# A hybrid attention encoder layer on one core: normalised rows made anew from x in the last stage, and another order of work at the front

**Profiler page.** One profiled execution on the slowest core, in us unless ns is written; L12 is line 12 of the kernel. 1 busy time (PEld: TensorE's weight loads), 2 busy tenths in 40 slices (PEclk: granted clock), 3 DMA queues, 4 the chain that ended last, 5 costly groups with the idle time before them and its releaser, 6 DMA issues.

```text
span 2796.3 us, 36592 instructions
## 1 busy us (share of the span) xinstructions
PE 2745.5 (98%) x12771; PEld 2295.3 (82%) x12771; DVE 1498.7 (54%) x1558; ACT 1174.3 (42%) x1373; POOL 161.1 (6%) x182
## 2 busy tenths in 40 slices
PE   6999999999999999999999999999999999999997
PEld 5878899988888888888888888888888888888886
DVE  7575457654545464545455545444444454645546
ACT  4344445533433443344344444444444434533332
POOL 4441001100000000000000000000000000000000
PEclk9999999999999999999999999999999999999998
DMA  6777644476666666666666666666666666666664
GB/s 195 203 229 214 195 132 128 148 204 180 187 179 193 176 200 191 180 188 177 195 177 196 190 194 187 195 190 187 198 190 192 190 188 195 204 211 211 212 206 153
DMA packets 275546, 528.46 MB, mean 189 GB/s; under 512 B 17481, under 2 KB 34741, under 8 KB 275428
## 3 DMA queue, kind: packets, MB, share of 16 engines
q1 hardware_dynamic: 268176, 506.79, 60.0%
q0 software_dynamic: 5664, 18.00, 2.6%
q10 hardware_dynamic: 1592, 2.18, 0.2%
HBM read 518.44 MB, written 8.46 MB: 188 GB/s over the span
## 4 chain that ended last, share of the span: by engine, by line
PE 95%; DVE 2%; DMA 2%; issue 0%; ACT 0%; POOL 0%; SPq 0%; DVEq 0%; ACTq 0%
PE acc L473 30%; PE acc L475 30%; PE acc L474 30%; DMA w_raw<-in_w_in 1%; DVE w_lo L908 1%; PE bank L562 1%; PE bank L612 1%; PE bank L596 1%; DMA x_sb<-in_x 0%; PE bank L580 0%; DVE resid L1287 0%; PE bank L554 0%; PE bank L602 0%; PE bank L663 0%; ACT w_hi L719 0%
## 5 line engine op out<-in xcount | busy, mean ns | idle before, releaser
L908 DVE TENSOR_TENSOR w_lo<-w_raw,w_hi 128x1024 fp32r<-128x1024 f32 (+2 forms) x992 | 1191.9, 1210 | 1128.5 <-ACT w_hi L719 1124.5
L719 ACT ACTIVATE w_hi<-w_raw 128x1024 fp32r<-128x1024 f32 (+2 forms) x992 | 1008.7, 1026 | 1159.5 <-PE acc L475 1102.4
L473 PE MATMUL acc<-w_hi,oper_hi 128*128 128x512 f32 (+1 forms) x3328 | 1298.9, 390 | 13.3 <-DVE w_lo L908 9.3
L475 PE MATMUL acc<-w_hi,oper_lo 128*128 128x512 f32 (+1 forms) x3328 | 1286.3, 387 | 0.0
L474 PE MATMUL acc<-w_lo,oper_hi 128*128 128x512 f32 (+1 forms) x3328 | 1284.8, 386 | 0.0
L473 PEld LDWEIGHTS acc<-w_hi,oper_hi 128*128 128x128 f32 x3328 | 626.3, 188 | 138.1 <-DVE w_lo L908 8.2
L475 PEld LDWEIGHTS acc<-w_hi,oper_lo 128*128 128x128 f32 x3328 | 626.1, 188 | 126.9
L474 PEld LDWEIGHTS acc<-w_lo,oper_hi 128*128 128x128 f32 x3328 | 626.8, 188 | 121.7
L473 PE MATMUL acc<-w_hi,am_hi 128*128 128x512 f32 x256 | 99.6, 389 | 0.0
L474 PE MATMUL acc<-w_lo,am_hi 128*128 128x512 f32 x256 | 99.6, 389 | 0.0
L475 PE MATMUL acc<-w_hi,am_lo 128*128 128x512 f32 x256 | 99.6, 389 | 0.0
(11 more groups left out here) (204 smaller groups left out, 1277.8 us busy)
## 6 DMA issues: line engine op xcount, KB each, us to landing
w_raw<-in_w_in SPq DMA_DIRECT2D x672, 512.0 KB, 3.8
w_raw<-in_w_out SPq DMA_DIRECT2D x128, 512.0 KB, 3.7
w_raw<-in_w_o_mla SPq DMA_DIRECT2D x64, 512.0 KB, 3.6
w_raw<-in_w_o_dswa SPq DMA_DIRECT2D x32, 512.0 KB, 3.7
w_raw<-in_w_q_b SPq DMA_DIRECT2D x32, 384.0 KB, 3.5
w_raw<-in_w_in SPq DMA_DIRECT2D x32, 288.0 KB, 3.5
w_raw<-in_w_kv_b SPq DMA_DIRECT2D x32, 256.0 KB, 2.8
x_sb<-in_x SPq DMA_DIRECT2D x4, 1024.0 KB, 9.1
```

The costliest lines, as they stand in the source:

```text
L473: pe.matmul(y, hi[:, k, tok(t)], wh, start=first, stop=False)
L475: ins = pe.matmul(y, lo[:, k, tok(t)], wh, start=False, stop=last)
L719: act.activation(w_hi[:, n % RING, 0:w], w_raw[:, n % RING, 0:w], ACT.Copy).then_inc(w_hi_ready, 1)
L908: dve.tensor_tensor(w_lo[:, n % RING, 0:w], w_raw[:, n % RING, 0:w], w_hi[:, n % RING, 0:w].bitcast(F32), ALU.subtract).then_inc(w_lo_read ...
```

**Timings so far.**

| | before |
|---|---|
| times | 2793.18 / 2796.23 / 2797.00 us |
| profiled execution: its time; its span | 2798.13 us; 2796.3 us |
| TensorE busy | 2745.5 us (98%) |
| VectorE, ScalarE, GpSimd busy | 1498.7, 1174.3, 161.1 us |
| read, written | 518.44, 8.46 MB |
| mean rate over the span | 188 GB/s |
| chain that ended last | PE 95%, DVE 2%, DMA 2% |

**Reference program.**

```python
D_MODEL, SEQ = 4096, 256                     # x (1, 256, 4096) float32
h = layer_norm(x, emb_ln_g, emb_ln_b)        # rows minus mean, over sqrt(var + 1e-5), times g, plus b
proj = h @ w_in[0]                           # 4096 columns in; split into 9 parts:
q_a, kv_a, dq, dk, dv, g_mla, g_dswa, r_mla, r_dswa = jnp.split(proj, IN_OFFSETS, axis=-1)
a = mla_attention(q_a, kv_a, q_a_norm_g[0], w_q_b[0], kv_a_norm_g[0], w_kv_b[0])
y_mla = (a * jax.nn.silu(g_mla)) @ w_o_mla[0]
b = dilated_mixture(dq, dk, dv, rel_bias)
y_dswa = (b * jax.nn.silu(g_dswa)) @ w_o_dswa[0]
merged = jax.nn.sigmoid(r_mla) * y_mla + jax.nn.sigmoid(r_dswa) * y_dswa
out = merged @ w_out[0]
h = layer_norm(DEEPNORM_ALPHA * h + out, ln_g[0], ln_b[0])   # h is wanted again here
```

**Change tried.** x arrives in eight parts instead of four, and is normalised in steps of 2, 2, 4, 8, 8, 8 tiles of 128 columns instead of four of 8. In the first chunk the eight matmuls of a slot that need no low part of h are issued first, then the transposes ahead, then the four with the low part. Twelve identity matmuls are issued when the seventh part of x has arrived. `keep_h` and its loads and stores are gone; the row statistics are kept in `row_stats`, and in the last stage each block of x is loaded again with gain and offset rows, and VectorE makes h from it (`rows_again`).

```diff
-XPARTS = 4
+XPARTS = D // CW
+Z_CUTS = (0, 2, 4, 8, 16, 24, 32)
+WARM = 12
...
-VECTOR_STEPS = {"mla": 3, "dswa": 36, "out": 4}
+VECTOR_STEPS = {"mla": 3, "dswa": 36, "out": 8}
...
             def hT_pair(b):                                  # tensor
-                pe.wait_ge(z_ready, TT * (b // 4) + TT)
+                pe.wait_ge(z_ready, TT * (z_piece_of(2 * b + 1) + 1))
...
-            def before_hT(j):
+            def first_product(j, c):
                 if j == 0:
-                    for b in range(3):
-                        hT_pair(b)
-                elif j + 2 < KT // 2:
-                    hT_pair(j + 2)
-                pe.wait_ge(hT_lo, 2 * j + 2)
+                    hT_pair(0)
+                    hT_pair(1)
+                pe.wait_ge(hT_hi, 2 * j + 2)
+                pe.wait_ge(w_lo_ready, j + 1)
...
+                for a in range(2):
+                    for t in range(TT):
+                        y, k = acc[0][:, t, :], 2 * j + a
+                        pe.matmul(y, oper_hi[:, k, tok(t)], wh[a], start=k == 0, stop=False)
+                        pe.matmul(y, oper_hi[:, k, tok(t)], wl[a], start=False, stop=False)
+                if j + 2 < KT // 2:
+                    hT_pair(j + 2)
+                pe.wait_ge(hT_lo, 2 * j + 2)
+                for a in range(2):
+                    for t in range(TT):
+                        y, k = acc[0][:, t, :], 2 * j + a
+                        ins = pe.matmul(y, oper_lo[:, k, tok(t)], wh[a], start=False, stop=k == KT - 1)
+                ins.then_inc(slot_done, 1)
...
+            pe.wait_ge(x_loaded[XPARTS - 2], 16)
+            for n in range(WARM):
+                pe.matmul(bC[:, 0:P], ident[:, :], ident[:, :], start=True, stop=True)
...
+            split_hi(SECTIONS[0], None, chunk_ahead(0, 0), 0)      # scalar
             root(1)
-            for n in range(AHEAD):
-                split_hi(SECTIONS[0], None, chunk_ahead(0, n), n)
-            for b in range(AHEAD):
-                hT_pair(b)
+            split_hi(SECTIONS[0], None, chunk_ahead(0, 1), 1)
+            hT_pair(0)
+            hT_pair(1)
+            split_hi(SECTIONS[0], None, chunk_ahead(0, 2), 2)
+            hT_pair(2)
...
+                    if c.side == "yd_last" and j in (8, 10):        # vector
+                        rows_again(None, 0, (j - 8) // 2)
+                elif c.side[:3] == "fin" and j in (8, 10):
+                    rows_again(i, int(c.side[3]) + 1, (j - 8) // 2)
...
+            def rows_again(i, block0, t):
...
+                y = resid[:, t, cols]
+                steps.done(dve.scalar_tensor_tensor(out=y, in0=y, scalar=row_stats[:, t:t + 1], in1=g,
+                                                    op0=ALU.subtract, op1=ALU.mult))
+                steps.wait()
+                ins = dve.scalar_tensor_tensor(out=y, in0=y, scalar=row_stats[:, TT + t:TT + t + 1], in1=b,
+                                               op0=ALU.mult, op1=ALU.add)
...
             z_block(0)
+            z_block(1)
+            dve.tensor_copy(row_stats[:, 0:TT], stat[:, 4:6])
+            dve.tensor_copy(row_stats[:, TT:2 * TT], stat[:, 6:8])
             split_lo(SECTIONS[0], None, chunk_ahead(0, 0), 0)
             hT_pair(0)
-            z_block(1)
+            z_block(2)
             split_lo(SECTIONS[0], None, chunk_ahead(0, 1), 1)
             hT_pair(1)
+            z_block(3)
             split_lo(SECTIONS[0], None, chunk_ahead(0, 2), 2)
             hT_pair(2)
...
-            def keep_h(n):                                    # gpsimd
...
-                pool.dma_start(h_kept[n], x_sb[:, :, cols]).then_inc(h_stored, 16)
...
             for n in range(D // CW):
                 cols = slice(n * CW, (n + 1) * CW)
                 pool.wait_ge(slot_done, first + (KT // 2) * n)
-                pool.dma_start(resid[:, :, cols], h_kept[n]).then_inc(h_again[n % 2], 16)
+                if n >= 2:
+                    pool.wait_ge(h_done, n - 1)
+                pool.dma_start(resid[:, :, cols], x_rows[:, :, cols]).then_inc(x_again[n % 2], 16)
+                for row, vec in enumerate((emb_g, emb_b)):
+                    pool.dma_start(emb_rows[n % 2][:, row, :], vec[cols].rearrange("(a n) -> a n", a=1).broadcast_to([P, CW])
+                                   ).then_inc(emb_loaded[n % 2], 16)
```

More of the change, by code:

```diff
@@ L223, with z_piece_of @@
 ROWS = ROWS_LO + 3
+def z_piece_of(k):
+    return [n for n, end in enumerate(Z_CUTS[1:]) if k < end][0]
 def bias_dmas(head):
@@ L240, in program @@
     group_c = nc.inline_tensor(np.repeat(np.eye(NG, dtype=np.float32), GH, axis=1), name="group_const").ap()
-    h_kept = nc.dram_tensor("h_kept", (D // CW, P, TT, CW), F32).ap()
     bias_rows_d = nc.dram_tensor("bias_rows", (NG * GH, PITCH), F32).ap()
@@ L276, in program @@
         h_val = sb("h_val", R_C, [P, 4, SEQ])
-        emb_rows = [sb(f"emb_rows{n}", R_C + (4 + 8 * n) * K, [P, 2, CW]) for n in range(2)]
         gm_sb = sb("gm_sb", R_C, [P, TT, MLA_W])
@@ L309, in program @@
         wgt = sb("wgt", o + 3168, [P, NG, TT * QUAD])
-        TAIL = o + 3296
+        row_stats = sb("row_stats", o + 3296, [P, 2 * TT])
+        TAIL = o + 3328
         vecs = sb("vecs", TAIL, [NV, P])
@@ L340, in program @@
         shift_rows = sb("shift_rows", TAIL + 2 * K, [ROWS, SEQ], F32R)
+        emb_rows = [sb(f"emb_rows{n}", TAIL + (4 + 4 * n) * K, [P, 2, CW]) for n in range(2)]
         assert TAIL + 12 * K <= nc.sbuf_usable_end, (TAIL + 12 * K, nc.sbuf_usable_end)
@@ L375, in program @@
         bias_loaded = [sem(f"bias_loaded{n}") for n in range(2)]
-        (r_sig, merged, mT_ps, mTA_ready, mTB_ready, m_hi, m_lo, h_done, h_stored, ln_zeroed, ln_raw_loaded, ln_hi, ln_lo,
+        (r_sig, merged, mT_ps, mTA_ready, mTB_ready, m_hi, m_lo, h_done, ln_zeroed, ln_raw_loaded, ln_hi, ln_lo,
          shift_ready, shift_ps, shift_rows_ready, offsets_ps, y_done, stored) = (
-            sem(n) for n in ("r_sig", "merged", "mT_ps", "mTA_ready", "mTB_ready", "m_hi", "m_lo", "h_done", "h_stored",
+            sem(n) for n in ("r_sig", "merged", "mT_ps", "mTA_ready", "mTB_ready", "m_hi", "m_lo", "h_done",
                              "ln_zeroed", "ln_raw_loaded", "ln_hi", "ln_lo", "shift_ready", "shift_ps", "shift_rows_ready",
                              "offsets_ps", "y_done", "stored"))
-        emb_loaded, h_again, ln_g_loaded = ([sem(f"{name}{n}") for n in range(2)] for name in ("emb_loaded", "h_again", "ln_g_loaded"))
+        emb_loaded, x_again, ln_g_loaded = ([sem(f"{name}{n}") for n in range(2)] for name in ("emb_loaded", "x_again", "ln_g_loaded"))
         x_rows = x[0].rearrange("(p t) d -> p t d", t=TT)
@@ L488, in hT_pair @@
                 ins.then_inc(hT_ps, 1)
-            def before_hT(j):
+            def first_product(j, c):
                 if j == 0:
-                    for b in range(3):
-                        hT_pair(b)
-                elif j + 2 < KT // 2:
+                    hT_pair(0)
+                    hT_pair(1)
+                pe.wait_ge(hT_hi, 2 * j + 2)
+                pe.wait_ge(w_lo_ready, j + 1)
+                wh, wl = ([w[:, j % RING, a * CW:(a + 1) * CW] for a in range(2)] for w in (w_hi, w_lo))
+                for a in range(2):
[4 more added lines that the diff above has]
+                if j + 2 < KT // 2:
                     hT_pair(j + 2)
                 pe.wait_ge(hT_lo, 2 * j + 2)
+                for a in range(2):
[3 more added lines that the diff above has]
+                ins.then_inc(slot_done, 1)
             def bias_rows():
@@ L675, in _ @@
                                 pe.wait_ge(gains_ready, 1)
-                            before_hT(j)
+                            first_product(j, c)
+                            continue
                         if s.name == "unit0" and j == 0:
@@ L824, in side @@
                     k = int(c.side[2])
-                    if k == 2:
-                        act.wait_ge(h_stored, 16 * (D // CW))
                     act.activation(gm_sb[:, :, k * CW:(k + 1) * CW], acc[(s.chunk0 + ci - 1) % 2][:, :, :],
@@ L930, in aggregate @@
                 steps.wait()
+                dve.tensor_scalar(stat[:, 0:2], pair[:, :, 1], 1.0, LN_EPS, ALU.mult, ALU.add).then_inc(var_ready, 1)
                 dve.tensor_copy(stat[:, 4:6], pair[:, :, 0])
-                dve.tensor_scalar(stat[:, 0:2], pair[:, :, 1], 1.0, LN_EPS, ALU.mult, ALU.add).then_inc(var_ready, 1)
             def hT_pair(b):
@@ L1057, in side @@
                     if j in (1, 4):
-                        z_block(2 if j == 1 else 3)
+                        z_block(4 if j == 1 else 5)
                     if 0 < j and j + 2 < KT // 2:
@@ L1168, in side @@
                     dve.tensor_tensor(lo, ln_raw[ROWS_LO:ROWS, cols], lo.bitcast(F32), ALU.subtract).then_inc(ln_lo, 1)
+            def rows_again(i, block0, t):
+                cols = bass.ds(i * (2 * CW) + block0 * CW, CW) if i is not None else slice(block0 * CW, (block0 + 1) * CW)
```

(27 more changed lines are left out.)

**Effect.** The kernel needs nearly the same time, 0.43% less.

| | before | changed |
|---|---|---|
| median (lowest to highest), 5 executions each | 2797.0 us (2793.18 to 2800.01) | 2784.98 us (2783.21 to 2785.64) |
| ratio to before, with 95% interval | | 0.9957 (0.9943 to 0.997) |
| profiled execution: time; span | 2798.13; 2796.3 us | 2785.53; 2783.7 us |

The change takes 12.0 us off.

What follows compares the result with a forecast made beforehand. The prediction took TensorE, busy for 98% of the span, to bound the kernel. From 2796.2 us it took 5 us at the front and 12 us in the stretch of `keep_h`, giving 2779 us, with a range of 2772 to 2788.

Steps and rivals of the forecast that it cites:

- 5 us at the front: Kernel start to 38.55 us: earlier statistics, smaller first step, high parts first and identity matmuls together gain 5 us.
- 12 us in the stretch where `keep_h` ran: From 73 to 230 us: without `keep_h`, 12 of the 13.9 us of idle time and slow clock come back.
- The mechanism: 73 to 230 us: stalls wait for weight loads and `w_lo`, delayed by `keep_h`'s transfers, about 1 MB per block, and GpSimd passes.
- Finer parts of x end the statistics 1.5 us earlier: Statistics from 12.89 to 17.8 us: only two of the last eight follow the last arrival, about 1.5 us earlier.
- A smaller first step takes 1 us from the first transpose: First normalising step shrinks to a quarter, taking about another 1 us from the wait ending at 21.56 us.
- Identity matmuls save 1 us: First 12 transposes take 2.82 us, later ones 0.44 per four; identity matmuls ahead may save 1 us.
- Leading with the high parts hides most of the waits: Slots starting at 25.92 and 38.55 us: high parts first hide most of the 1.54 and 1.58 us GpSimd waits.
- the cap: At the front VectorE stays nearly full and limits the gain, counted as 5 us.
- The last stage cost TensorE nothing: Last stage: four more VectorE passes and 0.5 MB more per block cost TensorE nothing, VectorE 54% busy, DMA at 0.66.
- The feared way to the other side: Reloads stall the weight ring some 2.5 us in each of eight blocks, over 20 us, ending at 2802; slower chance 0.03.

**Why the time fell by 12 us and not by 17.**

The forecast was 2779 us in a range of 2772 to 2788, from 5 us at the front and 12 us in the stretch where `keep_h` ran. Measured were 2784.98 us. The direction and the place of the gain were right, both sizes were off, and a third term was missing. The two sizes missed in opposite ways, so their sum, 17.9 us against 17, is close by luck; the missing term is what separates 12 us from 17.

**The main cause of the gain** is that `keep_h`, the GpSimd routine that finished h in eight blocks and stored it, is gone from 85 to 230 us, while h is made anew in the last stage. With that part of the change alone the kernel took 2781.8 us, 15 us under before. From the bias-row matmuls, which close the front at 84 us, to the first product of the MLA stage 16.1 us less pass. TensorE's idle time of 9.3 us from 73 to 230 us fell to nothing, and the mean clocks of 0.66 behind the stalls became 1.00. The forecast found 13.9 us there, 9.3 of idle time and 4.6 of slow clock, and counted 12 of them. It was too careful by 4 us: all of it came back, and some 2 us more, which the runs do not split further.

**The mechanism was right as far as it went.** The forecast blamed the transfers and the GpSimd passes of `keep_h` together, and did not weigh them. Each alone is nearly harmless: before with only the transfers took 2782.88 us, with only the GpSimd passes 2782.47 us. Together they cost about 15. The transfers made the 288 KB weight loads land in 4.4 us instead of 3.0; the passes stretched VectorE's low parts of the weights from at most 1,228 to 2,346 ns. From 90 to 230 us TensorE lost 0.4 us to the one, 0.2 us to the other and 9.3 us to both. The Trainium skill, "SBUF — State Buffer", section "SBUF: two separate sides", calls the ports that VectorE and GpSimd share an exclusive lock, which an operation of VectorE with two inputs in SBUF and a GpSimd operation hold in turn for a whole instruction. By that rule the stretching is a wait for at most one GpSimd pass, and the trace agrees: the longest low part is 1,118 ns over 1,228, and the shortest of those GpSimd passes takes 1,260 ns.

**The front was over-counted: 1.8 us measured, 5 forecast.** Three of its four steps gave nothing.
- "Finer parts of x end the statistics 1.5 us earlier": they ended at 18.0 us against 17.8. The forecast took the arrival of x as given. In eight loads of 512 KB the last part was complete at 16.70 us, in four of 1 MB at 15.30; in the other kernels of the study it was 16.74 and 16.98 us with eight loads and 15.66 to 15.96 with four. VectorE kept up with the data and had two passes left behind the last arrival instead of four, which that delay used up. Why the finer loads are slower (363 instead of 396 GB/s from 5 to 12.6 us) was not tested.
- "A smaller first step takes 1 us from the first transpose": it came at 21.04 instead of 21.56 us, half of that, and later waits swallowed it.
- "Identity matmuls save 1 us": they did speed up the first slot, but without them the work behind the front started 0.9 us sooner.
- "Leading with the high parts hides most of the waits": this is the part that held. In both kernels TensorE waits for the same low part of GpSimd until 38.5 us; in the changed one eight matmuls of 0.23 us, 1.9 us in all, are done before it. That accounts for the whole gain. With the identity matmuls left out the wait is gone and the front gains 2.7 us. The forecast had named VectorE as the cap, which was busy for 17.16 of the 18.5 us from 20 to 38.5 us, and still counted 5 us.

**The missing term was +5.5 us.** TensorE stops for 3.35 us behind the last turn of the loop over the MLA units and then has a mean clock of 0.66 for 5 us. From the first to the last product with `qa_hi` 155.4 us pass instead of 149.9. The front brings it: with the changed front alone the kernel gained 2 us early, had the stop, and took 2798.4 us, no less than before (ratio 1.0001, 0.999 to 1.0012). What brings the stop is not the front's order or timing but the twelve identity matmuls, which are 48 instructions in the trace, 24 weight loads and 24 matmuls, ahead of the loop. Without them the changed kernel took 2779.86 us and had no stop. Twelve matmuls of 8 columns, put into an idle moment of the kernel with the new last stage alone, brought the stop and took it from 2781.8 to 2787.45 us. So instructions added ahead of the loop are shown to be the cause. That they act by moving the place of the loop's end in TensorE's program is the likeliest reading, since in this last pair they ran 480 us before the stop and did not delay the front.

The next step, that TensorE waits for its own code at the new place, was not shown directly. In the changed kernel one transfer of the instruction queue q8 falls into the stop; the transfers from 492 to 493 us are

```profile
q8 instruction: 1, 0.02, 7.9%
```

that is one packet of 0.02 MB. In each of the three kernels with the stop such a packet starts 0.5 to 0.7 us after TensorE has stopped and is through 1.4 us before it goes on. But the five kernels without the stop show it too, 1.3 to 1.8 us behind the start of the same last transposes where the three have 1.2 to 1.4 (before at 509.9 us), with TensorE running on. Over the whole kernel the five have 68 packets on this queue and the three 67; the profile does not name the engine that it serves. The Trainium skill, "Runtime: NRT & Kernel Launch", section "Instruction fetch mechanics", says that engines fetch code in blocks of 16 KiB, and that a taken branch out of the fetched blocks costs a fetch. The size of the packets agrees (1.11 MB in 68); the stop, though, stands behind the turn on which the loop is left, not behind a branch back.

**The last stage cost TensorE nothing**, as forecast: from the first `sig_m` (the first gate behind the loop) to the end the two kernels are 12.6 us apart throughout, though VectorE makes four more passes per block there. The feared way to the other side, reloads that stall the weight ring in every block, did not come: from 2340 to 2760 us TensorE has no wait.

What stays open: how the late loads and the slow low parts share the spare time of the ring, since leaving out one of them also moves the other in time; why x arrives later in eight loads; and at which distances from a block's end the stop begins and ends, as only one length, twelve matmuls, was tried, in two kernels.

**What to carry to other kernels.**

Two side jobs that are each harmless can together use up a ring's spare time, so measure them apart and together before blaming one. Finer loads help only if they do not arrive later: here the last of eight was complete 1.4 us behind the last of four, which cost what the finer steps saved. When a front is held by one engine (here VectorE, busy for 93% of the time from 20 to 38.5 us), only work that can be pulled ahead of its output gained. An edit that lengthens TensorE's program ahead of a loop can add a stop at that loop's end, so look for new waits of 3 us there before judging the edit itself. The profile may call such a wait "issue" or put it down to an engine: with the twelve small matmuls it named a low part of VectorE that the kernel without them did not wait for. Taking the identity matmuls out makes this kernel 5.1 us faster.

**What was not expected of the hardware.**

- Twelve matmuls more ahead of a loop, executed while TensorE was idle, made the kernel 5.65 us slower in the median. In the profiled executions, which are 4.2 us apart, that loop took 4.7 us longer, with a stop of 2.98 us at its end and a lower clock behind it.
- A stop of 3.35 us was followed by a mean clock of 0.66 over 5 us, and the loop took 5.5 us longer in all, 1.6 times the stop.
- x in eight loads of 512 KB was complete at 16.70 us, in four of 1 MB at 15.30 us, with 363 and 396 GB/s moved from 5 to 12.6 us.
